# Moving four modulation pairs and one gate projection forward, and a wait into the load queue

### What does this kernel compute?

```python
def trunk(x, c, ...):
    for layer in range(2):
        mod = c @ w_ada[layer] + b_ada[layer]
        shift, scale, gate = jnp.split(mod[:, None, :], 3, axis=-1)
        h = rms_norm(x, norm_g[layer]) * (1.0 + scale) + shift
        if layer % 2 == 0:
            z = h @ w_in_even[e]
            q, k, v, g_a, u, g_s = jnp.split(z, EVEN_SPLITS, axis=-1)
            # rope, sliding-window attention with sinks -> o_a
            # S5 scan over u, gelu, GLU -> o_s
            mixed = jnp.concatenate([o_a * jax.nn.silu(g_a), o_s * jax.nn.silu(g_s)], axis=-1)
            out = mixed @ w_out_even[e]
        else:
            # b, c, h, g projections, convolution over 3 frames
            out = (jax.nn.silu(g_c) * b_g * yc) @ w_out_odd[o]
        x = x + gate * out
    y = rms_norm(x, final_g)
```

### What does the change do?

Modulation pairs 8 to 11 run between frames tiles 9 and 14 instead of between the q projections, and their eight chunks are loaded between the cols loads of those tiles. Pair 8 would overwrite the norm rows `nb0`, which therefore get a bank of the ring. The load queue waits for `su_moved` before it issues the load of q2. q2's projection goes ahead of the sample's turn, gs0's ahead of the scores. The issue of `load_own` goes ahead of the squares of nat 14 and 15. The weight splits of layer 1 wait for `y3` in place of `gs0`.

```diff
@@ -76,7 +76,7 @@
 
 
 
-AFTER_DENSE = ("q0", "q1", "q3", "ga0", "ga2", "ga3", "gs1", "gs2", "gs3", "out0_0", "out0_2", "out0_4", "out0_7", "out0_7",
+AFTER_DENSE = ("ga2", "ga3", "gs1", "gs2", "gs3", "out0_0", "out0_2", "out0_4", "out0_7", "out0_7",
                "out0_7", "c1")
 
 
@@ -88,8 +88,10 @@
     for nats, ts_ in (((0, 1, 2, 3), (7, 8)), ((4, 5, 6, 7), (9, 10)), ((8, 9), (11,)), ((10, 11), (12,)), ((12,), (13,)),
                       ((13,), (14,)), ((14, 15), (15,))):
         seq += [("nat", i) for i in nats] + [("cols", t) for t in ts_]
+        if 10 <= ts_[-1] < 14:
+            seq += [("ada", 2 * ts_[-1] - 4), ("ada", 2 * ts_[-1] - 3)]
     seq.insert(seq.index(("cols", 11)), ("samp", 0))
-    ada = 16
+    ada = 24
     for name in DENSE:
         if name in ("q2", "ga0"):
             seq += [(x, i) for i in ((0,) if name == "q2" else (1, 2, 3)) for x in ("intra", "cout")]
@@ -109,6 +111,7 @@
 
     at, held, count, ring = {}, {}, {}, 0
     plain_from, wide_from = [LOADS.index(("dense", INDEX[name])) for name in ("k", "gs0")]
+    wide_from += 1
     more = [HOME0 + 2, HOME0 + 3, HOME0 + 4]
     plain_ring, wide_ring = [], []
     for n, what in enumerate(LOADS):
@@ -155,7 +158,7 @@
 VTILES = [(1, 2), (2, 3), (0, 1), (5, 4)]
 
 
-HOLD = {f"u{t}": 2 * KT + FIRST for t in range(FIRST)} | {"u4": 4, "u5": 4, "u6": 4, "u8": 14, "u9": 5}
+HOLD = {f"u{t}": 2 * KT + FIRST for t in range(FIRST)} | {"u4": 4, "u5": 4, "u6": 4, "u8": 18, "u9": 5, "nb0": 11}
 
 
 def order():
@@ -179,18 +182,18 @@
     uses += frames(0, 1, 2, 3)
     for k in range(KT):
         uses += [(f"ac{k}", ("ada_copied", k + 1)), (f"as{k}", ("gscale_set", k + 1))]
-    uses += frames(4, 5, 6) + [("brow", ("bias_set", 1))] + frames(7) + [("bsum", ("bias_step", 4))] + powers(0, 1, 2, 3)
-    uses += frames(8) + powers(4, 5, 6, 7) + halves(0, 0) + frames(9) + halves(0, 1) + frames(10) + [("nc0", ("mean", 1))] + states(0)
+    uses += frames(4, 5, 6) + [("brow", ("bias_set", 1))] + frames(7) + [("bsum", ("bias_step", 4))] + frames(8)
+    uses += powers(0, 1, 2, 3, 4, 5, 6, 7) + halves(0, 0) + frames(9) + halves(0, 1) + frames(10) + [("nc0", ("mean", 1))] + states(0)
     uses += frames(11) + [(f"tz{g}", ("kt_set", g + 1)) for g in range(2)] + frames(12) + states(1)
-    uses += frames(13, 14, 15) + inputs(1) + [("v", ("v_copied", 1))]
+    uses += frames(13, 14) + [("nb0", ("scaled", 16))] + frames(15) + inputs(1) + [("v", ("v_copied", 1))]
     uses += [("su", ("su_out", 1)), ("vt", ("v_ready", 1)), ("vs", ("v_ready", 2))] + states(2)
-    uses += [("k", ("cos_part", 1)), ("q0", ("cos_part", 2)), ("q1", ("cos_part", 3)), ("uts", ("us_turned", 1))]
-    uses += states(3)
-    uses += [("q2", ("cos_part", 4)), ("q3", ("cos_part", 5))] + [(f"ga{i}", ("gate", i + 1)) for i in range(4)]
+    uses += [("k", ("cos_part", 1)), ("q0", ("cos_part", 2)), ("q1", ("cos_part", 3)), ("q2", ("cos_part", 4))]
+    uses += [("uts", ("us_turned", 1))] + states(3)
+    uses += [("q3", ("cos_part", 5))] + [(f"ga{i}", ("gate", i + 1)) for i in range(4)] + [("gs0", ("gate", 5))]
     scores = lambda t: [(f"s{t}_{j}", ("exped", 4 * t + n + 1)) for n, j in enumerate(PAIRS)]
     uses += scores(0) + [(f"y{a}", ("gelu", 2 * a + 2)) for a in range(4)]
     for t in range(4):
-        uses.append((f"gs{t}", ("gate", 5 + t)))
+        uses += [(f"gs{t}", ("gate", 5 + t))] if t else []
         uses += [(f"pt{t}_{a}", ("pt_dve" if a % 2 else "pt_act", 2 * t + a // 2 + 1)) for a in range(4)]
         uses += scores(t + 1) if t < 3 else []
         uses.append((f"o{t}", ("mixed_a", t + 1)))
@@ -222,7 +225,6 @@
             kept.append((n + HOLD[name], b))
         else:
             queue.append(b)
-    uses["nb0"] = (ADA_BANK, 1, ("mod_set", 1))
     return uses
 
 
@@ -427,7 +429,7 @@
 
         def pair_free(n):
 
-            return filled(DENSE[n - NPAIR] if n >= NWHOLE + NPAIR else "gs0")
+            return filled(DENSE[n - NPAIR] if n >= NWHOLE + NPAIR else "y3")
 
         def pair_of(n):
 
@@ -535,6 +537,8 @@
                     sp.dma_start(samp, t_in["samp"]).then_inc(E["samp_loaded"], 16)
                     continue
                 before = AT[kind, i][2]
+                if (kind, i) == ("dense", INDEX["q2"]):
+                    sp.wait_ge(E["su_moved"], 16 * NS)
                 if before:
                     wait_used(*before)
                 elif AT[kind, i][0] >= HOME0:
@@ -569,8 +573,6 @@
                 part, m = divmod(n, 4)
                 if m == 0 and part > 1:
                     pe.wait_ge(E["mod_set"], part - 1)
-                if m == 0 and part == 2:
-                    pe.wait_ge(E["scaled"], 16)
                 for i in (2 * n, 2 * n + 1):
                     pe.wait_ge(*loaded(("ada", i)))
                 for odd in range(2):
@@ -907,25 +909,28 @@
             bias_row()
             frames_tile(7)
             bias_sum()
-            for n in range(4):
-                b_powers(n)
             frames_tile(8)
-            for n in range(4, 8):
+            for n in range(8):
                 b_powers(n)
             turn_inputs(0, range(4))
             frames_tile(9)
             turn_inputs(0, range(4, 8))
+            ada_pair(8)
             frames_tile(10)
+            ada_pair(9)
             sample_sums()
             chunk_states(0)
             frames_tile(11)
             toeplitz_rows()
             frames_tile(12)
+            ada_pair(10)
             chunk_states(1)
             frames_tile(13)
+            ada_pair(11)
             frames_tile(14)
             own_rows()
             frames_tile(15)
+            ada_turn(2)
             turn_inputs(1)
             project_whole("v", None, 0, 0, W, ready=lambda k: ("h_hi", 2 * k + 2))
             for i in range(4):
@@ -934,22 +939,18 @@
             chunk_states(2)
             project_whole("k", None, 0, 0, W)
             project_whole("q0")
-            ada_pair(8)
             project_whole("q1")
+            project_whole("q2")
             turn_sample()
-            ada_pair(9)
             chunk_states(3)
-            project_whole("q2")
-            ada_pair(10)
             project_whole("q3")
-            ada_pair(11)
             project_whole("ga0")
             project_whole("ga1")
-            ada_turn(2)
             project_whole("ga2")
             ada_pair(12)
             project_whole("ga3")
             ada_pair(13)
+            project_whole("gs0")
             pe.wait_ge(E["roped"], 5)
             pe.wait_ge(E["v_ready"], 2)
             pe.wait_ge(E["masks_set"], 2)
@@ -975,7 +976,8 @@
                                        kt8(slot(("cout", c0 + half)))[:, at, :], start=False, stop=True)
                 mm.then_inc(fills(f"y{a}"), 1)
             for t in range(4):
-                project_whole(f"gs{t}")
+                if t:
+                    project_whole(f"gs{t}")
                 turn_probs(t)
                 if t < 3:
                     scores(t + 1)
@@ -1283,11 +1285,12 @@
             round_frames(14)
             out(11)
             set_toeplitz()
+            load_own()
             square_frames(14, 15)
             round_frames(15)
-            load_own()
             out(12)
             out(13)
+            gather(2)
             out(14)
             out(15)
             act.wait_ge(E["mod_set"], 1)
@@ -1312,9 +1315,9 @@
             act.dma_start(mask_in, t_in["mask"]).then_inc(E["mask_loaded"], 16)
             for n, name in enumerate(["q0", "q1", "q2", "q3"]):
                 swap(name, n + 1)
-            gather(2)
             for i in range(4):
                 gate_tanh(f"ga{i}", i)
+            gate_tanh("gs0", 4)
             exps(0)
             act.wait_ge(E["masks_set"], 2)
             for a in range(4):
@@ -1327,7 +1330,8 @@
             act.wait_ge(*filled("y1"))
             act.dma_start(x, t_in["xw"][:, :, KVH:SAMP]).then_inc(E["x_loaded"], 16)
             for t in range(4):
-                gate_tanh(f"gs{t}", 4 + t)
+                if t:
+                    gate_tanh(f"gs{t}", 4 + t)
                 if t == 2:
                     gather(3)
                 turned(t)
@@ -2045,6 +2049,7 @@
             for k in range(2, KT):
                 scale(0, k)
             turned_inputs(1, range(3, 8))
+            set_mod(2)
             dve.wait_ge(*filled("v"))
             dve.tensor_copy(vT, bank("v")[:, 0:W]).then_inc(E["v_copied"], 1)
             dve.wait_ge(*filled("vt"))
@@ -2062,10 +2067,10 @@
             rotate(1)
             cos_part("q1", 2)
             rotate(2)
+            cos_part("q2", 3)
+            rotate(3)
             turned_sample()
             turn_states(3)
-            cos_part("q2", 3)
-            rotate(3)
             recurrence(3)
             cos_part("q3", 4)
             rotate(4)
@@ -2079,12 +2084,12 @@
             do(dve.tensor_scalar(bglu_half[:, :], v("b_glu")[:, 4:8], 0.5, None, ALU.mult))
             for i in range(4):
```

(6 more changed lines are left out.)

### What does the profiler show before the change?

How to read it: one execution, slowest core, us unless ns; L and a number is a source line. 1 busy time by engine, 2 the same in 40 slices (tenths; PEclk the granted TensorE clock), 3 DMA queues, 4 the chain that set the end, 5 groups by cost and what they waited for, 6 DMA issues and landing times.

```text
span 484.9 us, 8688 instructions; the slowest of 8 cores (477.4 to 484.9 us)
## 1 busy us (share of the span) xinstructions
PE 430.5 (89%) x3446; PEld 348.0 (72%) x3446; DVE 297.2 (61%) x622; ACT 179.9 (37%) x375; POOL 120.1 (25%) x82
## 2 busy tenths in 40 slices
PE   2899998799999895499999799999899999998981
PEld 1687675688787463277685567778599999998970
DVE  3555999887793885099448714223686685446433
ACT  3433366551601612023366723211353533444410
POOL 2400021020400000000000241110048797884810
PEclk9999999799999999599999969999999999999995
DMA  8996875719887999934164267688717665560004
GB/s 224 331 319 196 280 248 160 276 42 320 215 227 119 303 319 318 350 113 141 72 175 177 102 246 259 197 299 302 228 77 270 210 193 161 182 201 6 1 0 89
DMA packets 37804, 96.33 MB, mean 199 GB/s; under 512 B 5220, under 2 KB 16516, under 8 KB 37636
## 3 DMA queue, kind: packets, MB, share of 16 engines
q1 hardware_dynamic: 30624, 89.26, 58.3%
q10 hardware_dynamic: 7140, 6.52, 4.4%
HBM read 90.22 MB, written 5.55 MB: 198 GB/s over the span
## 4 chain that ended last, share of the span: by engine, by line
PE 57%; DVE 16%; DMA 10%; SPq 6%; issue 4%; ACT 3%; POOL 1%; POOLq 0%; DVEq 0%; ACTq 0%
PE banks L781 11%; PE banks L613 11%; PE banks L614 10%; PE banks L615 10%; SPq L507 5%; DMA frames_mem<-su_scratch 4%; PE banks L1004 3%; DMA raw<-in_ada 3%; PE banks L579 2%; PE banks L720 2%; DVE ts L1831 2%; DMA raw<-in_cols 2%; DMA sin_t<-in_dense 1%; POOL pair L1465 1%; DVE ssm L1731 1%
## 5 line engine op out<-in xcount | busy, mean ns | idle before, releaser
L613 PE MATMUL banks<-hh,pair 128*128 128x262 f32 (+1 forms) x320 | 92.1, 288 | 2.5 <-DVE hl L1845 1.4
L615 PE MATMUL banks<-hh,pair 128*128 128x262 f32 (+1 forms) x320 | 91.1, 285 | 0.0
L614 PE MATMUL banks<-hl,pair 128*128 128x262 f32 (+1 forms) x320 | 91.0, 285 | 0.0
L1465 POOL TENSOR_TENSOR pair<-raw,pair 128x1024 fp32r<-128x1024 f32 x24 | 59.4, 2491 | 39.1 <-ACT pair L1068 39.1
L613 PEld LDWEIGHTS banks<-hh,pair 128*128 128x128 f32 x320 | 60.4, 189 | 5.1 <-issue 4.5
L615 PEld LDWEIGHTS banks<-hh,pair 128*128 128x128 f32 x320 | 60.5, 189 | 0.0
L614 PEld LDWEIGHTS banks<-hl,pair 128*128 128x128 f32 x320 | 60.4, 189 | 0.0
L1465 POOL TENSOR_TENSOR pair<-cos_t,pair 128x1024 fp32r<-128x1024 f32 x7 | 17.2, 2464 | 153.5 <-ACT pair L1068 153.5
L781 PE MATMUL banks<-u_rows,plain 128*128 128x264 f32 (+1 forms) x144 | 36.9, 410 | 0.0
L781 PEld LDWEIGHTS banks<-u_rows,plain 128*128 128x128 f32 x144 | 26.6, 189 | 10.9 <-issue 7.0
L1919 DVE SCALAR_TENSOR_TENSOR late<-banks,mod,late 128x6 f32<-128x6 f32 (+2 forms) x32 | 9.9, 349 | 36.9 <-PE banks L781 24.0
(11 more groups left out here) (319 smaller groups left out, 909.2 us busy)
## 6 DMA issues: line engine op xcount, KB each, us to landing
raw<-in_dense SPq DMA_DIRECT2D x34, 512.0 KB, 6.4
raw<-in_ada SPq DMA_DIRECT2D x30, 512.0 KB, 7.9
raw<-in_nat SPq DMA_DIRECT2D x16, 512.0 KB, 6.8
plain<-in_ada SPq DMA_DIRECT2D x12, 512.0 KB, 16.2
raw<-in_cols SPq DMA_DIRECT2D x9, 512.0 KB, 5.7
plain<-in_dense SPq DMA_DIRECT2D x9, 512.0 KB, 16.9
cos_t<-in_dense SPq DMA_DIRECT2D x8, 512.0 KB, 4.7
sin_t<-in_dense SPq DMA_DIRECT2D x8, 512.0 KB, 5.6
```

The source lines that it names most:

```text
L613: pe.matmul(o, ah, bh, start=first_, stop=False)
L614: pe.matmul(o, ah, bl, start=False, stop=False)
L615: return pe.matmul(o, al, bh, start=False, stop=last_)
L1465: pool.tensor_tensor(low, slot(("dense", n)), hi.bitcast(F32), ALU.subtract)\
```

### How fast was the old version?

| what | value |
|---|---|
| median of 3 runs | 485.31 us |
| the profiled execution | 486.68 us |
| its span (slowest core, 7) | 484.9 us |
| spans of the 8 cores | 477.4 to 484.9 us |
| mean granted TensorE clock by core | 0.955 to 0.962 |
| TensorE busy | 430.5 us (89%) |
| VectorE busy | 297.2 us (61%) |
| ScalarE busy | 179.9 us (37%) |
| GpSimd busy | 120.1 us (25%) |
| DMA | 96.33 MB, mean 199 GB/s |

### Did it help?

Change in run time: +4.6%.

The changed kernel takes 506.89 us (median of 4 runs, 505.64 to 509.11). The ratio to the kernel before is 1.0456, 95% interval 1.0419 to 1.0493: slower by 4.6%. The profiled execution took 509.11 us.

The account below looks back on a forecast made before the run. TensorE was taken to set the pace, held up by waits for the sample's inputs (12.8 us) and, through VectorE, the Toeplitz stores (7.9 us). Late stores against gains were summed as 485.3 - 4.5, giving 481 us, range 471 to 493.

Parts of the forecast that it names:

- the mechanism of the price: Load queue: eight more loads share five ring slots; cols 15 waits for ada 23's slot, stores start 17 to 19 us later.
- 4 us of waiting: TensorE at frames tile 15: the tile waits some 4 us because cols 15 is issued later.
- about 143 us instead of 123.88: Issue of cols 15: after frames 13, ending just before 140.8 us, and two moved pairs with their loads.
- the 32 Toeplitz stores in 20 us instead of 26: Stores ahead of VectorE's scaling: if less is in flight, they run in 20 us instead of 26.
- 29.4 us late instead of 12: VectorE's scaling of the own columns: forecast to start about 12 us later than 155.4.
- the sample's turn near 207 us, 6 us late: TensorE's turn of the sample's inputs: v starts 12 us late, the turn moves from 201 to near 207, +6.
- the gains as a whole: After the late scaling: q2 (3.76 us) done before the sample's move, about 4 of 12.8 us waiting kept, gs0 off the later path.
- 1 us early at the scores: TensorE at the attention scores: reaches them about 1 us early, with q2's cosine part already behind VectorE (-2).
- 4 us for gs0: Later path on TensorE: gs0, 3.76 us, moves to where TensorE waits anyway, giving -4.
- 1 us from less stalling: Rest of the kernel: some 1 us comes back because there is less stalling.
- The case named for the slow side, 492 us: Stores still take 26 us from 145 us, v comes 19 us late, the clock falls in the new gap: 492 us.

### Why was the prediction right and wrong?

The forecast was 481 us, a small gain, and 471 to 493; the kernel took 506.89 us, 4.6% slower.

**The main cause.** The load queue is held by TensorE's modulation pairs. Each frames tile needs two loads, nat, which ScalarE squares, and cols, which is split for TensorE. Each weight chunk of a pair takes one of the five slots that these loads share, the next load into that slot waits until the pair has read it, and every load behind stands too. TensorE in turn waits, through ScalarE, for those loads. With the same eight loads kept but that wait gone (the pairs multiplied resident data, so they did not wait for their chunks either) the kernel took 482.2 us instead of 506.9, beside 481.5 of the kernel before; with pairs and loads alone added to the kernel before it took 512.8 to 517.9. On core 7 SyncE issues nothing between 117.5 and 139.50 us, the DMA falls to 2 GB/s from 130 to 140, and the next load follows 0.06 us after pair 10's end at 139.44. The Trainium skill, "DMA: Bandwidth & Descriptors", section "Anatomy of one DMA — SWDGE (gpsimd) path", says that DMA engines do not wait on semaphores and that the issuing sequencer waits before it dispatches; the section describes the path by GpSimd, and here the issuer is SyncE. The trace agrees: the wait stands in SyncE's sequence, and the loads behind it are not issued.

**Right: the mechanism of the price.** It was forecast that cols 15 would take the slot of chunk 23, wait for the pair behind frames 13, and delay the 32 Toeplitz stores and with them VectorE's scaling of the own columns. All of it is in the trace: the stores begin 0.47 us after the issue of cols 15, the last is issued by 181.95 us, and scaling starts at 184.79. Where 4 us of waiting were forecast at frames 15, TensorE waited 3.53 us just ahead of that tile.

**Wrong: cols 15 issued at "about 143 us instead of 123.88".** This is the step that failed, and it is the size of a term. Cols 15 was issued at 159.23 us, 35.4 us late instead of 19. The sum took the end of frames 13 from the kernel before (140.8 us) and added 2 us for two pairs with their loads. But every one of the four pairs holds the queue by the same rule, not only the last, and frames 13 itself ended at 157.8 us, 17 us later. Some 7.4 us of that were there before pair 10 started: chunk 18, with nat 10 behind it, was issued 0.06 us after pair 8's end, and ScalarE waited 16.88 us for nat 10. At pair 10 the queue stood with chunk 23, and nat 13 and cols 14 behind it; ScalarE waited 16.64 us for nat 13, so it left a PSUM bank unread, and the chunk states waited 6.66 us for it. The rest is pair 10 itself, 1 us, and work at a lower granted clock (0.86 and 0.82 from 130 to 150 us). A wait in a loop of three engines was counted once, at its end, and not as it feeds itself. With pairs 10 and 11 a tile or so sooner on TensorE, all loads the same, cols 15 was issued 22.6 us sooner and the time fell from 506.9 to about 495 us.

**Right in size, not shown in its reason: the 32 Toeplitz stores in 20 us instead of 26, because less is in flight.** They took 22.25 us. With the pairs and their loads alone on the kernel before, where they start as late, they took 25.14 us, so a late start does not make them short by itself. Scaling began 29.4 us late instead of 12, nearly all of the difference from the issue of cols 15.

**Wrong in size: the sample's turn near 207 us, 6 us late.** It came 26.2 us late. Of a start 12 us late, 6 us were to be back by then; of 29.4 us, 3.2 were. With the pairs back at their old place, where scaling starts as before, the sample was turned 8.7 us sooner on core 1 (186.0 against 194.7) with q2 already behind it. So the gain at the sample was there, and it is smaller behind the late stores: TensorE found q2's weights 2.7 us late, and did q2 in 5.27 us instead of 3.83, at a granted clock of 0.83 from 220 to 230 us.

**Nearly right: the gains as a whole.** From the scaling to the end 16.5 us were to come back; 12.8 did (29.4 late at the scaling, 16.6 at the end, on core 7). With the pairs undone and all else kept, the cores of die 0 took a median of 472.0 us against 478.3 before. The load queue's wait before q2 brings nearly all of that: without it they took 477.9 (on another chip, where the kernel before has 477.4), and the sample's copies 13.9 us instead of 1.9. The written terms do not add up to the forecast: 1 us early at the scores, 4 us for gs0 and 1 us from less stalling are 6 us and not 4.5. This is small beside the miss.

**The range.** The case named for the slow side, 492 us, gave the stores 26 us from 145. It too took 145 us from the undisturbed end of frames 13, so the upper bound rested on the same missed loop.

The sum, from whole kernels, each beside the kernel before on its chip: the change without the eight loads, 473.2 beside 483.5 (-10); with the loads but no wait for the pairs, 482.2 beside 481.5 (+1, so the traffic and shared slots cost 9 to 11); the whole change, 506.9 beside 485.3 (+22, so the waits between queue and pairs cost 21 to 25). The first two are single executions. The medians over all cores with a granted clock of 0.95 or more agree on the traffic: 464.6 us without the loads and 473.3 with them.

**Open.** It wasn't tried how the 9 to 11 us divide between 4 MB of traffic and five slots shared by eight more users. TensorE's wait for its own chunks was only taken away together with the queue's wait for the pairs; on core 7 it shows as 2.00 us, at pair 9. The earlier issue of the own columns was not tried alone; in the changed kernel it came at 147.67 us on core 7 against 128.78 before, since ScalarE stood behind nat 13.

### What carries over to other kernels?

Before a load is put into a ring that one queue fills in order, write down for every load behind it what the slot's last reader waits for; if that reader stands behind the consumers of those very loads, times of the old trace can't be used for it. Move such a consumer ahead on its engine, or give it slots of its own. And a small transfer on the way to the critical engine is worth holding a bulk load back for, if the queue has nothing urgent behind it.

### What did the runs show that was not expected?

- 16 KB copies took a median of 13.9 us from issue to landing while bulk loads of 512 KB from another queue were in flight, and 1.9 us with the bulk loads held back, in otherwise equal kernels.
- 4 MB more in the load queue cost 9 us even when no load waited for a pair (482.2 against 473.2 us). There the DMA share of core 1 was 1.03 and 0.94 in the two stretches from 110 to 130 us, against 0.86 and 0.77 without the eight loads, so the tiles' own loads may have met a nearly full DMA; that this is the cause was not shown.
- The waits cost clock as well: from 180 to 190 us, with TensorE busy 3.5 of 10 us, the granted clock was 0.70, between the levels of 1.2 and 2.4 GHz as a mean over the stretch, and from 130 to 140 and 140 to 150 us, behind a wait of 4.48 us that ended at 128.17 and around the one of 6.66 us, it was 0.86 and 0.82 where the kernel before has 1.00. The Trainium skill, "TensorE: Matmul & The Clock Gate", "Part 1: The HAM clock gate (the "warmup" mystery)", says that the default state is throttled and that activity releases it. The trace agrees: from 200 to 210 us, with TensorE busy throughout, the granted clock is 1.00 again.
